# A narrowed chunk ring with a tenth weight pair, and a first job that starts on half of its gathered blocks

### What is the reference?

```python
mod_l = split((silu(c) @ w_mod + b_mod), 6)              # w_mod (2048, 6*2048); the same for c_ctx
n_l = modulate(rmsnorm(x), mod_l[0], mod_l[1])
z_l = n_l @ w_in                                         # (256, 3584)
q, k, v = z_l[:, :1024], z_l[:, 1024:1280], z_l[:, 1280:1536]   # context tokens: only k and v
attn = window_attention(rope(q), rope(k), v, k_c, v_c, sink)    # 8 heads, 2 kv heads
gm = chunk_gmlp(z_l[:, 1536:2560])
cv = conformer_conv(z_l[:, 2560:])                       # width 31, centred
h = x + mod_l[2] * (concat(attn, gm, cv) @ w_out)        # w_out (2048, 2048)
m = modulate(rmsnorm(h), mod_l[3], mod_l[4])
# router: sigmoid scores, the best of 4 groups, the best 2 of its 4 experts
y = sum over 16 experts of combine[:, e] * ((silu(m @ w_gate[e]) * (m @ w_up[e])) @ w_down[e])
out = h + mod_l[5] * y                                   # w_gate, w_up (16, 2048, 1024), w_down (16, 1024, 2048)
```

### What was edited?

The chunks from the `v` group on go through four slots (`NARROW`), so slots 4 and 5 become free earlier, and pair 3 of the first job is issued into them while chunks are still streamed. A tenth pair (`extra`) is added in SBUF; its room comes from tables and the scaled router weights, which now share space with other tiles, and from a smaller descriptor scratch. The first pair of the first job is issued into it ahead of the `q1` chunks. Pair 6 now also waits until all but eight of the half modulation rows are summed. VectorE's row sums stand elsewhere: six more ahead of the output projection, six fewer inside it. The modulation gate's chunks are spread over two groups, two half products move one head earlier, and the first job gathers eight of its 16 blocks ahead of its first chunk and the rest in two groups between chunks; its job table is made after the fifth chunk and not after the eighth. The diff, cut:

```diff
--- before.py
+++ after.py
@@ -79,7 +79,7 @@
     after = {
         (KV_, 1): [("qT", 0)], (Q1_, 0): [("convsum",)], (Q1_, 1): [("kT",)], (Q1_, 2): [("convsq",)], (V_, 2): [("qT", 1)],
     }
-    halves = {4: 0, 7: 1}
+    halves = {3: 0, 6: 1}
     hpos = 0
     for g in range(KV_, 7):
         for c in range(4):
@@ -88,10 +88,8 @@
             if busy:
                 seq.append(("head", hpos, 1))
             seq.append(("win", g, 4 * c + 3))
-            if g == KV_:
-                seq += [("gate", 3 * c + i) for i in range(3)]
-            elif g == Q1_ and c < 2:
-                seq += [("gate", 12 + 2 * c + i) for i in range(2)]
+            if g in (KV_, Q1_):
+                seq += [("gate", 2 * c + i + (8 if g == Q1_ else 0)) for i in range(2)]
             seq += after.get((g, c), [])
             if busy:
                 seq.append(("head", hpos, 2))
@@ -112,12 +110,11 @@
             seq += after.get((g, c), [])
     seq += [("shift_rows",), ("hT", 3, 0), ("hT", 3, 1), ("logits", 3), ("gate_b", 0), ("fold",), ("gate_b", 1),
             ("busy", 4), ("route", 1)]
-    for k in range(KT):
+    for k in range(KT // 2):
         seq.append(("first", k))
-        if k in (7, 11):
-            seq.append(("route", 2 if k == 7 else 3))
-        if k == 9:
+        if k == 5:
             seq.append(("kind",))
+    seq += [("route", 2)]
     return seq
 
...
@@ -132,6 +129,12 @@
 CHUNK_STEPS = [s for s in SCHEDULE if s[0] in ("mod", "wout", "gate") or (s[0] == "win" and s[2] == first_row(*s[1:]))]
 NPRE = len(CHUNK_STEPS)
 NUMBER = {s: n for n, s in enumerate(CHUNK_STEPS)}
+
+
+NARROW, NARROW_SLOTS = NUMBER["win", V_, 0], 4
+PLACE = [(n - NPRE) % (PRE_SLOTS if n < NARROW else NARROW_SLOTS) for n in range(NPRE)]
+EARLIER = [max((m for m in range(n) if PLACE[m] == PLACE[n]), default=n - PRE_SLOTS) for n in range(NPRE)]
+LANDINGS = [PLACE[:n + 1].count(PLACE[n]) for n in range(NPRE)]
 
 
...
@@ -238,8 +242,14 @@
         rope = rope_heads[:, 0:1024].rearrange("p (i t d) -> p i t d", i=4, t=TT)
         heads = rope_heads[:, 1024:2048]
 
+        job_slots = silu_c[:].rearrange("p k n -> p (k n)")
+
+        wr_scaled = late[:, 0:KT * NE].rearrange("p (k e) -> p k e", k=KT)
+
         def k_(name):
             at, n = CONST_AT[name]
+            if at >= LAST_COLS:
+                return job_slots[:, at - LAST_COLS:at - LAST_COLS + n]
             if at >= CONST_COLS:
                 return heads[:, at - CONST_COLS:at - CONST_COLS + n]
...
@@ -295,10 +305,10 @@
         job_pairs = [ring[:, i:i + 2, :].rearrange("p s n -> p (s n)") for i in (6, 0, 2, 4)]
         job_pairs += [big[:, MORE:MORE + 2 * CH], late[:, 0:2 * CH]]
 
-        job_pairs += [nT_all[:, 0:2 * CH], big[:, TT * D:2 * TT * D], once[:]]
+        job_pairs += [nT_all[:, 0:2 * CH], big[:, TT * D:2 * TT * D], once[:], extra[:]]
         total = nT_all[:, 0:TT * D].rearrange("p (t d) -> p t d", t=TT)
-        first_pairs = (0, 1, 8, 2, 3, 6, 7, 4, 5, 0, 1, 2)
-        next_pairs = (3, 4, 5, 0, 1, 2, 3, 4, 5, 0, 1, 2)
+        first_pairs = (9, 0, 1, 8, 2, 3, 6, 7, 4, 5, 0, 1)
+        next_pairs = (2, 3, 4, 5, 0, 1, 2, 3, 4, 5, 0, 1)
         acc = bufB[:].rearrange("p (c t) -> p c t", c=4)
         aT = bufA[:].rearrange("p (c t) -> p c t", c=4)
...
@@ -421,8 +428,15 @@
             sp.dma_start(const[:, 0:FIRST_CONSTS], consts[:, 0:FIRST_CONSTS]).then_inc(const_in, 16)
             for t in range(TT):
                 sp.dma_start(tokens[:, t, :], x[t * P:(t + 1) * P, :]).then_inc(x_in[t], 16)
+            weights = (w_gate, w_up, w_down)
             for n, (kind, *at) in enumerate(CHUNK_STEPS):
-                sp.wait_ge(slot_free, n + 1)
+                if n == NARROW + NARROW_SLOTS:
+                    sp.wait_ge(slot_free, used_chunk(NARROW - 1))
+                    sp.dma_start(job_pairs[3], weights[5 // 4][FIRST_EXPERT, 5 % 4]).then_inc(job_landed[3], 16)
+                if n == NUMBER["win", Q1_, 0]:
+                    sp.dma_start(job_pairs[first_pairs[0]], weights[0][FIRST_EXPERT, 0]) \
+                        .then_inc(job_landed[first_pairs[0]], 16)
+                sp.wait_ge(slot_free, used_chunk(EARLIER[n]))
                 to = slot(n)
                 if kind == "mod":
                     j, p, q = at
...
@@ -435,14 +449,14 @@
                     src = w_out[at[0] * 4 + at[1]]
                 else:
                     src = w_gmod[at[0]]
-                sp.dma_start(to, src).then_inc(landed[place(n)], 16)
+                sp.dma_start(to, src).then_inc(landed[PLACE[n]], 16)
                 if n == NUMBER["win", Q0_, 12]:
                     sp.dma_start(const[:, FIRST_CONSTS:], consts[:, FIRST_CONSTS:CONST_COLS]).then_inc(table_in, 16)
-            weights = (w_gate, w_up, w_down)
-            for i in (5, 2, 0, 1, 3, 4, 6, 7, 8, 9, 10, 11):
+            for i in (6, 3, 1, 2, 4, 7, 8, 9, 10, 11):
                 s = first_pairs[i]
                 if s == 6:
                     sp.wait_ge(slot_free, used(U_))
+                    sp.wait_ge(half_step, HALF_SLOTS + 6 * KT - 8)
                 elif s == 8:
                     sp.wait_ge(half_free, 8)
                     sp.wait_ge(gatedT_done, 1)
@@ -453,8 +467,8 @@
                     sp.wait_ge(logit_done, 1)
                 elif s == 5:
                     sp.wait_ge(cand_ready, 1)
-                elif i < 9:
-                    sp.wait_ge(slot_free, used_job(2 * s + 1 - SLOTS))
+                elif i < 10:
+                    sp.wait_ge(slot_free, used_job(2 * s - 1 - NARROW_SLOTS) if s else used_chunk(NARROW - 1))
                 else:
                     sp.wait_ge(slot_free, used_job(2 * first_pairs.index(s) + 1))
...
@@ -511,9 +525,31 @@
             for m in range(HALF_SLOTS, 6 * KT):
                 load_rows(m)
 
+            pool.wait_ge(half_step, HALF_SLOTS + 6 * KT)
+            pool.dma_start(job_slots[:], consts[:, LAST_COLS:ALL_COLS]).then_inc(slots_in, 16)
+
 
         @block.tensor
         def _(pe):
+            def first_gather(k):
+                if k == 0:
+                    pe.wait_ge(first_ready, 1)
+                    pe.wait_ge(bcast_saved, 6)
+                elif k > 2:
+                    pe.wait_ge(first_saved, k - 2)
+                bank = (S[0], S[1], M)[k % 3]
+                for t in range(TT):
+                    mm = pe.matmul(bank[:, 0:BLK], tokens[:, t, k * P:(k + 1) * P], oh_rows[:, t, :],
+                                   start=(t == 0), stop=(t == TT - 1))
+                mm.then_inc(gathered, 1)
+
+            def candidates():
+                pe.wait_ge(cand_ready, 1)
+                for t in range(TT):
+                    for i in range(2):
+                        mm = pe.transpose(C[0][0:CAND, (2 * t + i) * P:(2 * t + i + 1) * P], cand[:, t, i, :], ident)
+                mm.then_inc(candT_done, 1)
+
             pe.wait_ge(const_in, 16)
             pe.wait_ge(silu_done, 1)
...
@@ -521,7 +557,7 @@
                 kind = step[0]
                 n = NUMBER.get(step if kind != "win" else (kind, step[1], first_row(*step[1:])))
                 if n is not None:
-                    pe.wait_ge(landed[place(n)], 16 * len(range(n, -1, -PRE_SLOTS)))
+                    pe.wait_ge(landed[PLACE[n]], 16 * LANDINGS[n])
                 if kind == "mod":
                     j, p, c = step[1:]
                     if c == 0 and j:
...
@@ -916,13 +935,16 @@
                     if 1 in parts:
                         pe.wait_ge(outs_saved[0], j)
                 for m, out_b in ((0, Gb), (1, Ub)):
-                    if m == 1 and first:
-                        table()
-                    elif m == 1:
+                    if m == 1 and not first:
                         if place:
                             pe.wait_ge(xg_ready, j + 1)
                         scatter(j, 0, parts=ahead)
                     for i in range(8):
+                        if first and m == 0 and i in (2, 4):
+                            for k in range(2 * i + 4, 2 * i + 8):
+                                first_gather(k)
+                            if i == 2:
+                                candidates()
                         w = arrived(8 * m + i).rearrange("p (k f) -> p k f", k=2)
                         if first and m == 0:
                             pe.wait_ge(first_saved, 2 * i + 2)
@@ -937,6 +959,8 @@
                                 mm = pe.matmul(out_b[1][REST * f:REST * (f + 1), :], rows[1][:, k, :],
                                                w[:, kk, f * N:(f + 1) * N], start=(k == 0), stop=(k == KT - 1))
                         mm.then_inc(slot_free, 1)
+                        if first and m == 0 and i == 4:
+                            table()
                         if place == "lead" and m == 0 and i in (1, 3, 4, 5):
                             gather(j + 1, (1, 3, 4, 5).index(i), oh_second, j * 4)
                 if not first:
...
@@ -1155,8 +1179,8 @@
                 if h == 5:
```

(37 more changed lines are left out.)

### What does the profiler show before the change?

The page is one execution under the profiler, slowest core; times in us unless marked ns, Lnnn a source line. Parts: engine busy times, 40 slices in busy tenths (PEclk is TensorE's granted clock), DMA queues, the critical chain, the costliest instruction groups (busy, mean ns, idle before and its releaser), DMA issues.

```text
span 1447.4 us, 20580 instructions
## 1 busy us (share of the span) xinstructions
PE 1299.3 (90%) x8742; PEld 618.0 (43%) x8743; DVE 423.1 (29%) x803; ACT 209.1 (14%) x488; POOL 73.6 (5%) x138
## 2 busy tenths in 40 slices
PE   6899999999989998999999999997887887878857
PEld 4556444545445465433632543442442442333223
DVE  2002885877666340202111201021110111111112
ACT  2002101343001133100200110110110110011001
POOL 0001301121322000000000000000000000000000
PEclk9999999999999899999999999999999999999988
DMA  9999659687998899999999999999999999999996
GB/s 380 409 420 384 252 233 397 217 279 271 346 377 313 334 368 426 427 426 424 427 427 415 418 428 427 411 428 427 429 427 428 427 430 428 429 429 428 427 428 263
DMA packets 57450, 559.56 MB, mean 387 GB/s; under 512 B 6688, under 2 KB 6816, under 8 KB 20768
## 3 DMA queue, kind: packets, MB, share of 16 engines
q1 hardware_dynamic: 42768, 504.35, 83.4%
q0 software_dynamic: 14320, 52.01, 9.9%
q10 hardware_dynamic: 288, 2.10, 0.3%
HBM read 556.34 MB, written 2.10 MB: 386 GB/s over the span
## 4 chain that ended last, share of the span: by engine, by line
PE 52%; DMA 39%; DVE 5%; issue 2%; ACT 1%; DVEq 0%; SPq 0%; ACTq 0%
DMA ring<-w_up_dram 11%; PE ps L932 9%; DMA ring<-w_gate_dram 9%; PE ps L937 8%; PE ps L640 7%; DMA ring<-w_half_dram 6%; PE ps L899 5%; PE ps L956 4%; DMA ring<-w_down_dram 4%; DMA big<-w_up_dram 4%; PE ps L962 3%; DVE once L1311 3%; DMA ring<-w_in_dram 3%; PE ps L634 2%; PE ps L645 2%
## 5 line engine op out<-in xcount | busy, mean ns | idle before, releaser
L1680 DVE TENSOR_TENSOR big<-ps,big 128x1024 f32<-128x1024 f32 x60 | 70.7, 1220 | 306.5 <-PE ps L885 161.0
L937 PE MATMUL ps<-ring,big 128*64 128x512 f32 x560 | 132.9, 608 | 22.1 <-DMA ring<-w_up_dram 10.6
L640 PE MATMUL ps<-ring,big 128*128 128x512 f32 x320 | 148.1, 602 | 2.9 <-DMA ring<-w_in_dram 2.3
L1311 DVE SCALAR_TENSOR_TENSOR once<-ring,silu_c,once 128x1024 f32<-128x1024 f32 x96 | 123.2, 1283 | 62.9 <-DMA ring<-w_half_dram 57.2
L899 PEld LDWEIGHTS ps<-probs,big 128*128 128x128 f32 x1024 | 119.2, 191 | 44.3 <-issue 37.6
L899 PE MATMUL ps<-probs,big 128*128 128x96 f32 x1024 | 129.8, 280 | 1.9 <-DVE probs L1684 1.9
L932 PE MATMUL ps<-ring,early 128*32 128x256 f32 x1408 | 90.4, 406 | 30.8 <-DMA ring<-w_up_dram 18.3
L753 PE MATMUL ps<-ring,big 128*128 128x512 f32 x240 | 109.5, 614 | 0.0
L640 PEld LDWEIGHTS ps<-ring,big 128*128 128x128 f32 x320 | 58.4, 191 | 70.4 <-issue 64.8
L937 PEld LDWEIGHTS ps<-ring,big 128*64 128x64 f32 x560 | 36.2, 137 | 104.6 <-issue 66.9
L962 PE MATMUL ps<-ring,once 128*64 128x512 f32 x336 | 77.5, 598 | 3.4 <-DMA ring<-w_down_dram 3.4
(11 more groups left out here) (320 smaller groups left out, 1094.0 us busy)
## 6 DMA issues: line engine op xcount, KB each, us to landing
ring<-w_down_dram SPq DMA_DIRECT2D x48, 2048.0 KB, 23.4
ring<-w_up_dram SPq DMA_DIRECT2D x46, 2048.0 KB, 23.0
ring<-w_gate_dram SPq DMA_DIRECT2D x33, 2048.0 KB, 22.1
ring<-w_half_dram POOLq DMA_DIRECT2D x96, 512.0 KB, 5.9
big<-w_up_dram SPq DMA_DIRECT2D x18, 2048.0 KB, 22.3
ring<-w_mix_dram SPq DMA_DIRECT2D x32, 1024.0 KB, 11.0
late<-w_down_dram SPq DMA_DIRECT2D x16, 2048.0 KB, 23.7
big<-w_gate_dram SPq DMA_DIRECT2D x15, 2048.0 KB, 25.4
```

The source lines that it names most:

```text
L640: mm = pe.matmul(ps[:, b + t, :], nT[:, k, t * P:(t + 1) * P], w, start=(k == 0), stop=(k == KT - 1))
L937: mm = pe.matmul(out_b[1][REST * f:REST * (f + 1), :], rows[1][:, k, :], w[:, kk, f * N:(f + 1) * N], start=(k == 0), stop=(k == KT - 1))
L1311: stt(total, half_slots[:, m % HALF_SLOTS, :], silu_c[:, m % KT, 0:1], total, ALU.mult, ALU.add) \
L1680: tt(y, Yb[:, 2 * h:2 * h + 2, :].rearrange("p a n -> p (a n)"), y, ALU.add).then_inc(summed, 1)
```

### What were the times without the change?

| | |
|---|---|
| time before, median of 3 runs | 1443.22 us (1439.74 to 1447.37) |
| the profiled execution's own time | 1449.17 us |
| its span | 1447.4 us |
| mean granted TensorE clock | 0.975 |
| TensorE busy | 1299.3 us, 90% |
| VectorE busy | 423.1 us, 29% |
| ScalarE busy | 209.1 us, 14% |
| GpSimd busy | 73.6 us, 5% |
| moved by DMA | 559.56 MB, mean 387 GB/s |

### What did the forecast say?

Reads and TensorE nearly level, later DMA alone, so only gains before 520 us count: 7 of at most 10.6 us from waits and clock, hardly 1 us from gathers, total about 8 us, giving 1435 us, range 1427 to 1444.

### What happened to the run time?

Slower: a run takes 0.7% more time than it did.

The changed kernel took 1455.2 us (median of 6 runs, 1452.22 to 1459.84), the kernel before 1445.3 us (median of 6 runs beside it). One of those six took 3280.18 us, and why is not known; the median of the other five is 1443.22 us. The ratio is 1.007 with a 95% interval of 1.0047 to 1.0093: slower, where 1435 us and faster was forecast. The profiled execution of the change took 1459.84 us (span 1458.0 us), that of before 1449.17 us (span 1447.4 us), so the two traces are 10.6 us apart; the medians are 9.9 us apart.

A forecast was written before the change was run, and what follows sets the result against it.

The forecast's parts named there:

- Six row sums moved earlier, at no cost: Six VectorE row sums moved earlier, with pair 6 held back, remove most of 10.6 us of TensorE waits and slow clock.
- the 7 us that the forecast took for the waits and the clock: Before 520 us: taken from at most 10.6 us, waits of 4.7 and 1.5, clock losses of 2.4 and an estimated 2.
- the wait for the residual add: TensorE waits 4.7 us for VectorE's residual add, which stands behind starving row sums; most of this was to go.
- the second: TensorE's further wait at 460 to 480 us, 1.55 us in the kernel before; most of it was to go.
- Pair 6 is out of the way: At 460 to 480 us, pair 6 is held back and no longer stands ahead of a half modulation row.
- The row that had waited 14.23 us: A half modulation row at 460 to 480 us, waiting 14.23 us on its DMA right behind pair 6.
- Behind the last half product 2.4 us are lost to the clock: Behind the wait at 460 to 480 us, 16 matmuls take 9.47 us where others take 7.06; most was to go.
- The reads are 5 to 12 us ahead at 520 us: Expert weight reads, with the tenth pair and pair 3 issued earlier, are 5 to 12 us ahead at 520 us.
- The reads cannot set the end alone; what they gain beyond TensorE is lost: In the job loop, reads gained beyond about 8 us are lost, because TensorE frees the looped pairs no sooner.
- Starting the first job after eight gathers removes 1 us: At the first job, starting after eight gathers removes hardly 1 us, as TensorE is busy there already.
- The way to the other side, 1452 us: Four slots starve the projections, rows still end at 477 us, stalls lower the clock: 1452 us; chance of slower 0.07.
- its first link: In the projections, four slots instead of six starve TensorE while added pairs and rows share the DMA engines.

### Why was the prediction wrong?

**The main cause.** The change places six more of VectorE's row sums ahead of the first attention head. Their rows come by DMA, and beside SyncE's chunks a row lands only every 3.8 us there, so VectorE takes the head's maximum at 258.3 us and not at 250.5 us. TensorE waits 9.2 us for the head's probabilities, and the spatial product of the gating starts 11.3 us late. With the row sums alone put back the kernel took 1447.76 us, ratio 1.0005 to the kernel before, where the whole change had 1.007. The moved sums cost this time only together with the rest of the change: moved alone in the kernel before, they left its time as it was (1446.85 us, ratio 0.9999).

**Why the stall was not won back.** Moved alone in the kernel before, the sums cost TensorE a stall too (waits of 10.3 us at the heads, the spatial product 12.0 us late). But with the rows summed ahead, the output product has fewer waits, the last half modulation product starts without one, and the 30 us behind it run at the full clock. In the changed kernel pair 6, 2 MB, is issued at 470.12 us and the last row at 473.71 us behind it. The row takes 10.47 us, TensorE waits 1.3 us, and the half product and the 16 matmuls behind it take 14.4 us instead of 10.9 us. Holding pair 6 until every row was summed, one number of the diff, let the last row land in about 5 us, removed the wait, and gave 1451.44 us, ratio 1.0026. Keeping the ring of chunks at six slots with pair 3 read in its turn gave 1450.73 us, ratio 1.0022, with no wait there either. That pair 6 delays the row is shown; how much of the time it costs is less sure. With only the first job's gathers put first again, which changes nothing ahead of them, the row took 9.30 us behind pair 6, and TensorE did not wait: that kernel took 1453.97 us, ratio 1.0055, with an interval (1.0034 to 1.0077) that overlaps the one of pair 6 held back (1.0009 to 1.0043).

Point by point:

- *Six row sums moved earlier, at no cost.* This is the step that failed. The forecast counted what they free in the output product and charged nothing where they went. In the kernel before, over 220 to 260 us, DMA moved 380 GB/s already and VectorE waited for rows up to 4.3 us in front of the first head. The move put a wait of 9.2 us there. Of the 7 us that the forecast took for the waits and the clock, 2.8 us came by the start of the last half product and none behind it: the wait for the residual add only fell from 4.7 to 3.4 us, with a clock of 0.91 over its 20 us slice instead of 0.84, the second from 1.55 to 1.3 us, and the 16 matmuls behind it took 9.54 us, as before (9.47).
- *Pair 6 is out of the way.* It failed too. Its new condition, 88 of 96 rows summed, was met before 464 us; what held it to 470.12 us were the last chunks of the narrowed ring, and there it stands in front of the last row. The row that had waited 14.23 us is free of it (ahead of the last one, the longest row in the chain of waits from 400 us on now takes 8.27 us), but the last row, which TensorE waits for, takes 10.47 us.
- *Behind the last half product 2.4 us are lost to the clock.* The mechanism was right and the size nearly so. In the change it was 3.4 to 3.5 us against the kernels without a wait there, 2.4 us of it in the 16 matmuls (9.54 us against 7.11 us) and 0.9 us in the half product itself (2.73 us against 1.84 us). A further 2.6 us were lost to a second fall of the clock ahead of the first gather, in five of the eight kernels traced. The forecast does not have this fall, and it came once without the wait.
- *The reads are 5 to 12 us ahead at 520 us.* This failed. They were 3.4 MB, 8 us, ahead at 480 us, with the DMA engines full over 460 to 480 us (0.99), and level at 520 us (330 GB/s on average up to there in both kernels), as SyncE's queue waited 15.0 us for the last row's sum.
- *The reads cannot set the end alone; what they gain beyond TensorE is lost.* This was hardly tested, as there was no lead. With the row sums put back the average up to 520 us was 337 against 330 GB/s, 3.6 MB or 8.5 us ahead, and the kernel took 1447.76 us, no gain on the kernel before (ratio 1.0005). In the change TensorE was 9.9 us late at the first job's down product and the end came 10.6 us late.
- *Starting the first job after eight gathers removes 1 us.* It added some: from the first gather to the down product 27.4 us against 26.0 us before, and 26.4 us with all gathers put first again. About 1 us is the order. The other 0.4 us is ScalarE's copy of the tokens (3.70 us), which waits for pair 6's chunks: the tenth pair moves pair 6 one place back in the order, so the copy began at 545.36 us with the up product ending at 547.0 us (before, 534.11 us and 537.5 us), and the copy of the transposed hidden rows had to come behind it.
- *The way to the other side, 1452 us.* The side and nearly the size were right, and that is in part luck. The forecast gave it a chance of 0.07, and its first link did not hold: TensorE waited for no chunk between 150 and 480 us with four slots. The narrowed ring hurts by putting off the last output chunks to 470 us, and with them pair 6. The rows ended at 485.5 us and not at 477 us, and the clock did fall behind the stalls (0.60 over 260 to 270 us, 0.65 over 485 to 490 us).

**What stays open.** With pair 6 behind the rows the ratio is still 1.0026; the stall less what comes back, and the first job's 1.3 us, are of that size, but they were not taken out together. The spread of the gate's chunks and the smaller descriptor scratch were never taken out alone. With the row sums back, the trace has the first job's down product 4.2 us and the end 4.1 us ahead of the kernel before, and the medians have no gain (ratio 0.9985 to 1.0026): the profiled execution was one of the fastest of ten, so differences of some 4 us between single traces do not settle anything by themselves. With the tenth pair and pair 3 read behind the output product's chunks the ratio was 1.0086, but that also made TensorE wait 6.0 us for the last row, so what the early reads are worth is not known.

### What carries over to other kernels?

When work is moved to an earlier place on an engine, price it at the new place: read who waits for the engine there and whether the data of the moved work will have landed, not only the wait that it leaves behind. When a large transfer is held back for the sake of small ones, hold it behind the last of them, or it lands in front of the one that everything waits for. A wait of 1 or 2 us on TensorE may cost more behind it than in itself (3.4 us here), so take its price from traces without it, and from more than one, as the clock also falls for other reasons.

### What did the runs show of the hardware?

**Small reads beside a full queue.** In the changed kernel a row of 512 KB landed every 3.8 us from 241 to 257 us (the row sums above), some 137 of the 415 GB/s that were moved, while SyncE's chunks had the rest. The table of queues for 240 to 260 us:

```profile
q1 hardware_dynamic: 753, 5.41, 65.1%
q0 software_dynamic: 820, 2.90, 36.4%
```

SyncE's queue (q1) moved 753 packets and 5.41 MB, GpSimd's (q0), with the rows, 820 packets and 2.90 MB. The packets are nearly one to one, 7.2 and 3.5 KB each, which leaves the rows about a third of the bytes. The Trainium skill, DMA: Bandwidth & Descriptors, section "Queues, rings and completion order", says that each DMA engine goes round the queues with work for it packet by packet; these counts agree with it.

**Clock behind a short wait.** TensorE had been busy without a break from 445 us, waited 1.3 us at 484.2 us, and the changed kernel's windows show what followed:

```profile
480.00:485.00 5.00, 4.25 (x10) 1.52 (x8) 0.79 (x1) 0.00 (x0) 0.00 (x0) 1.00 0.25 99
485.00:490.00 5.00, 4.45 (x19) 3.42 (x20) 1.09 (x3) 0.17 (x1) 0.54 (x1) 0.65 0.39 92
490.00:495.00 5.00, 5.00 (x9) 2.10 (x8) 0.00 (x0) 0.00 (x0) 0.00 (x0) 0.67 0.96 400
495.00:500.00 5.00, 5.00 (x64) 2.41 (x62) 0.16 (x1) 0.00 (x0) 0.00 (x0) 1.00 1.02 436
...
510.00:515.00 5.00, 5.00 (x26) 1.90 (x28) 2.85 (x18) 2.36 (x4) 0.00 (x0) 0.54 1.02 436
```

The clock goes to half, that is from 2.4 to 1.2 GHz, for part of the windows from 485 to 495 us. This fall stands in each of the four traces with a wait ahead of the half product (1.3 to 6.0 us) and in none of the four without. The clock falls a second time at 510 us, behind idle time at 505 to 510 us where TensorE was busy 3.73 of 5 us. The second fall does not need the first: with all gathers put first TensorE did not wait at the half product, was busy 3.73 of 5 us over 500 to 505 us, and the clock was 0.51 in the next window. Nor does such idle time always bring it: with pair 6 held behind the rows TensorE was busy 3.79 of 5 us over 505 to 510 us, and the clock stayed at 1.00 through the whole stretch. What decides it is not settled. The Trainium skill, TensorE: Matmul & The Clock Gate, section "Part 1: The HAM clock gate", puts it that "the default state is throttled, and activity releases the throttle"; the end of the first fall at 495 us, after work without a break, agrees with it.
